# Linear attention's next to last tile: state updates ahead of the norm factors; norm vectors loaded later

### What does this kernel compute?

```python
h = rmsnorm(x, attn_norm_g)                      # x * rsqrt(mean(x*x) + eps) * g
(qa, ka, va, qi, ki, wi, qg, kg, vg, g_lr, g_out, qm, g_branch) = split_cols(h @ w_in)
# ... indexer, sparse attention, cross-attention into memory tokens ...
def step(S, xs):                                 # gated linear attention, per chunk
    qe_c, kd_c, v_c, dec_c, oi_c = xs
    o = oi_c + jnp.einsum('bihk,bhkv->bihv', qe_c, S)
    S = S * dec_c[..., None] + jnp.einsum('bjhk,bjhv->bhkv', kd_c, v_c)
    return S, o
o_g = rmsnorm(o_g, gla_out_norm_g).reshape(B, T, H_G * DV_G) * jax.nn.silu(g_out)
merged = gt[0] * (o_a @ w_branch_a) + gt[1] * (o_g @ w_branch_g) + gt[2] * (o_m @ w_branch_m)
x1 = x + merged @ w_out
y = x1 + hmoe(x1, ...)                           # 32 experts, two for each token
```

### Which lines change?

SyncE sends for g_x after the second tile of x instead of after the first. GpSimd builds all its masks before it sends for the norm vectors instead of after. At n = NT - 2 = 3 in linear attention's loop on VectorE, the state update of round 6 and the mask of tile 4 come ahead of the norm factors of tile 3; in the other turns they stay behind.

```diff
@@ sync: loads of x
             for t in range(NT):
                 sp.dma_start(xt[:, t, :], x_tile[t]).then_inc(X_IN[t], 16)
-                if t == 0:
+                if t == 1:
                     sp.dma_start(g_x, a["attn_norm_g"].partition_broadcast(P)).then_inc(gx_in, 16)
@@ vector: loop of linear attention
                     updated_s(2 * n - 1)
                     updated(n)
                     gla_gated(n - 1)
+                if n == NT - 2:
+                    updated_s(2 * n)
+                    masked(n + 1)
                 norms(n)
-                if n + 1 < NT:
+                if n + 2 < NT:
                     masked(n + 1)
                     updated_s(2 * n)
@@ gpsimd: the masks (22 of the 25 steps) ahead of the loads of the vectors
             band(ident, 1.0, [([[-1, P]], 0, 1), ([[1, P]], 0, -1)])
+            band(ones, 1.0, [])
+            for cum, suf, n in ((cum_p, suf_p, P // CHUNK), (cum_s, suf_s, B)):
+                ...
+            band(tri, 1.0, [([[1, P]], 0, -1)])
+            ...
             g.dma_start(g_mem, a["mem_norm_g"].partition_broadcast(P)).then_inc(g_norm_in, 16)
             ...
             g.dma_start(wga[RANK:RANK + 1, :], a["b_gla_gate_up"]).then_inc(gain_in, 16)
-
-            band(ones, 1.0, [])
-            ...
```

More of the change, by code:

```diff
@@ L2548, in _ @@
             band(ident, 1.0, [([[-1, P]], 0, 1), ([[1, P]], 0, -1)])
+            band(ones, 1.0, [])
+            for cum, suf, n in ((cum_p, suf_p, P // CHUNK), (cum_s, suf_s, B)):
+                w = P // n
+                band(cum, 1.0 / GATE_TEMP, [([[1, P]], 0, -1), ([[-w, n], [0, w]], 0, 1)])
+                band(suf, 1.0 / GATE_TEMP, [([[-1, P]], -1, 1)] + [([[w, n], [0, w]], w - 1, -1)] * (suf is suf_s))
+            band(tri, 1.0, [([[1, P]], 0, -1)])
+            band(before, 1.0, [([[1, P]], -1, -1)])
+            band(other, 0.0, [([[-TB, B], [0, TB]], 0, 1), ([[TB, B], [0, TB]], TB - 1, -1)], NEG)
+            band(bsel[:, :], 1.0, [([[-TB, B]], 0, 1), ([[TB, B]], TB - 1, -1)])
+            assert made[0] == N_CONST
             g.dma_start(g_mem, a["mem_norm_g"].partition_broadcast(P)).then_inc(g_norm_in, 16)
```

### What did one profiled run look like?

One profiled execution on the slowest core, in us unless ns is written; L12 is line 12 of the kernel. 1 busy time (PEld: TensorE's weight loads), 2 busy tenths in 40 slices (PEclk: granted clock), 3 DMA queues, 4 the chain that ended last, 5 costly groups with the idle time before them and its releaser, 6 DMA issues.

```text
span 1577.4 us, 17063 instructions
## 1 busy us (share of the span) xinstructions
PE 1473.8 (93%) x6538; PEld 866.5 (55%) x6538; DVE 648.2 (41%) x1735; ACT 326.7 (21%) x783; POOL 114.6 (7%) x175
## 2 busy tenths in 40 slices
PE   5999999998899999988999999999999996998777
PEld 3664555445467754456577644575566455555443
DVE  4425489304564441444445344334455144111014
ACT  3114210212210101124200011244410042222120
POOL 6000000111100000001000100010000001111100
PEclk9999999999899999999999999999999996999999
DMA  7521421110432425416222431022022938999998
GB/s 217 191 54 41 144 57 27 54 54 0 121 96 66 160 107 169 151 41 219 76 67 69 164 104 44 14 81 81 27 47 72 388 121 314 411 419 420 421 421 348
DMA packets 130929, 239.58 MB, mean 152 GB/s; under 512 B 13484, under 2 KB 91308, under 8 KB 115872
## 3 DMA queue, kind: packets, MB, share of 16 engines
q1 hardware_dynamic: 116864, 186.70, 33.2%
q0 software_dynamic: 13984, 51.77, 9.0%
HBM read 215.79 MB, written 28.74 MB: 155 GB/s over the span
## 4 chain that ended last, share of the span: by engine, by line
PE 83%; DMA 9%; DVE 5%; ACT 2%; issue 1%; POOL 0%; SPq 0%; POOLq 0%; DVEq 0%; ACTq 0%
PE ps L824 19%; PE ps L657 19%; PE ps L843 7%; PE ps L1352 4%; PE ps L1278 4%; DMA bulk<-in_w_exp_down 4%; PE ps L772 3%; PE ps L1375 3%; PE ps L751 2%; DMA arena<-in_w_exp_down 2%; PE ps L844 2%; PE ps L866 2%; PE ps L790 1%; PE ps L1219 1%; PE ps L1201 1%
## 5 line engine op out<-in xcount | busy, mean ns | idle before, releaser
L824 PE MATMUL ps<-bulk 128*128 128x512 f32 x688 | 302.3, 595 | 3.1 <-DVE mix L2133 1.5
L824 PEld LDWEIGHTS ps<-bulk 128*128 128x128 f32 x688 | 129.0, 191 | 156.8 <-issue 152.8
L657 PE MATMUL ps<-arena 128*128 128x320 f32 x496 | 138.2, 433 | 0.0
L843 PE MATMUL ps<-bulk 128*128 128x512 f32 x256 | 135.2, 610 | 0.0
L657 PEld LDWEIGHTS ps<-arena 128*128 128x128 f32 x496 | 94.2, 190 | 39.6 <-DVE arena L2103 0.5
L1352 PE MATMUL ps<-bulk,arena 128*64 128x256 f32 x624 | 85.0, 388 | 10.5 <-DMA bulk<-in_w_exp_gate 4.0
L657 PE MATMUL ps<-arena,bulk 128*128 128x320 f32 x312 | 88.5, 432 | 0.0
L844 PEld LDWEIGHTS ps<-bulk 128*128 128x128 f32 x256 | 48.6, 190 | 61.2 <-issue 61.2
L1352 PEld LDWEIGHTS ps<-bulk,arena 128*64 128x64 f32 x624 | 54.4, 140 | 37.6 <-issue 18.8
L657 PE MATMUL ps<-bulk 128*128 128x320 f32 x264 | 73.4, 433 | 0.9 <-ACT arena L1492 0.9
L1278 PE MATMUL ps<-bulk 128*128 128x512 f32 x160 | 70.6, 595 | 2.6 <-issue 2.6
(11 more groups left out here) (452 smaller groups left out, 2077.2 us busy)
## 6 DMA issues: line engine op xcount, KB each, us to landing
bulk<-in_w_in SPq DMA_DIRECT2D x48, 512.0 KB, 3.9
bulk<-in_w_exp_down SPq DMA_DIRECT2D x22, 1024.0 KB, 25.7
bulk<-in_w_exp_gate SPq DMA_DIRECT2D x20, 1024.0 KB, 28.6
bulk<-in_w_exp_up SPq DMA_DIRECT2D x19, 1024.0 KB, 22.4
bulk<-in_w_in SPq DMA_DIRECT2D x7, 2048.0 KB, 10.0
arena<-in_w_exp_up SPq DMA_DIRECT2D x13, 1024.0 KB, 28.3
arena<-in_w_exp_gate SPq DMA_DIRECT2D x12, 1024.0 KB, 23.7
arena<-in_w_exp_down SPq DMA_DIRECT2D x10, 1024.0 KB, 29.1
```

Of the source, the lines that this page charges most:

```text
L657: return [mm(dst, w[:, k, :], x[:, k, :], start=k == 0, stop=k == KH - 1) for k in range(KH)]
L824: last = mm(ps[4 + n % 2][:, :], lhs[:, k, tok:tok + P], ring[f % 2][:, k, :], start=k == 0, stop=k == KD - 1)
L843: mm(ps[b][:, 0:TP], tw[s][:, k, :], hT[:, k, 0:TP], start=k == 0, stop=k == KD - 1)
```

### What were the times without the change?

| | |
|---|---|
| median of 3 runs | 1577.04 us (1576.94 to 1578.58) |
| the profiled execution | 1579.12 us, span 1577.4 us |
| TensorE matmul busy | 1473.8 us, 93% |
| VectorE busy | 648.2 us, 41% |
| ScalarE busy | 326.7 us, 21% |
| GpSimd busy | 114.6 us, 7% |
| chain that ended last | PE 83%, DMA 9%, DVE 5%, ACT 2% |
| mean granted TensorE clock | 0.979 of full speed |

### What was predicted before the run?

The prediction took TensorE, 93% busy, to wait in two places: the opening, bound by the loads of x, and linear attention's fourth tile. 1577.0 - 2.5 - 4.5 = 1570.0 us, range 1566.0 to 1574.5.

### What happened to the run time?

The edit saved 0.57% of the run time.

Timed against each other, 20 runs each, the kernel took 1572.09 us (median; 1566.53 to 1577.82) and the kernel before 1582.2 us (1574.41 to 1589.12): a ratio of 0.9943, 95% interval [0.9928, 0.9959], so about 9.0 us faster (1582.2 x 0.0057), between 6.5 and 11.4. The two medians themselves lie 10.1 us apart; what follows goes by the ratio, to which the interval belongs. The profiled execution took 1575.41 us with a span of 1573.7 us.

The account below looks back on a forecast made before the run.

Parts of the forecast that it names:

- both places: TensorE's waits in the opening and in linear attention's fourth tile; time taken out of either should reach the end: 2.5 and 4.5 us.
- The opening: Start of the kernel, bound by the loads of x: last tile 2.5 us earlier, the first projection moving with it.
- the term for the vectors: Opening: vectors sent behind GpSimd's masks; only their bytes leave the front of the queue, 2.5 us for x's last tile.
- The second tile ahead of g_x: Opening: x's second tile, sent before the 512 KB g_x, reaches ScalarE some 3 us earlier than 9.52 us.
- Linear attention: Fourth tile: state update runs ahead of norm factors and mask; TensorE's product of 433.88 starts at about 429.4, 4.5 us saved.
- Nothing behind looks able to absorb it: Behind both places: the savings reach the end, since expert weights are requested as TensorE frees their places.
- The strongest way to a slower kernel: Vectors delay first weight slabs 5 us, later norm factors cost 4 us in the last tile: 1579 us; slower 0.04.

### Why was the prediction right, and where its sizes were off?

The main cause of the 9 us: two waits of TensorE got shorter, the one for the first tiles of x (4.3 us at the first projection) and the one for VectorE's state update in the fourth tile of linear attention (5.4 us up to the merge behind linear attention in the two profiles compared, 4.3 against the mildest profile of the old order). With the opening alone changed the kernel took 0.9977 of its time, with the order in linear attention alone 0.9975, with both 0.9943. The forecast of 7.0 us (1577.0 to 1570.0) named both places and the direction; the measured difference is 9.0 us (6.5 to 11.4). That the measured 1572.09 us lies only 2.1 us from the forecast time is partly luck: the kernel before, timed beside it, took 1582.2 us and not 1577.0, and the larger gain made up for it.

**The opening, forecast 2.5 us, measured 4.3.** The mechanism held: the first projection follows the last tile of x, which reached ScalarE at 11.90 us instead of 16.43, and the projection started at 23.09 instead of 27.38. What was mis-sized is the term for the vectors: the forecast gave the last tile 2.5 us because "only the vectors' bytes" leave the front of the queue. With g_mem left in front and only the eight small loads moved, the last tile came at 13.60 us, 2.83 us earlier; with all the vectors moved and g_x in its old place it came at 12.11, another 1.49. SyncE's queue by itself moved 0.81 MB in 2 us (from 10 to 12 us with the small loads gone). By that rate, as an estimate, the 0.52 MB of g_mem are worth 1.3 us, close to the 1.49 measured, and the 0.27 MB of the small loads 0.7 us, a quarter of the 2.83 measured. So the vectors cost more than their bytes, and the excess is in the small loads: with them beside it SyncE's queue moved 0.41 MB in those 2 us instead of 0.81.

The Trainium skill ("DMA: Bandwidth & Descriptors", section "Issuing engines are not separate DMA queues") says that loads issued by different engines run on the same 16 DMA engines and interleave. The trace agrees: in the first 10 us SyncE's queue moved 2.13 MB beside GpSimd's 0.52 MB, and 2.86 MB once GpSimd's was empty. The Trainium skill ("DMA: Bandwidth & Descriptors", section "Why small descriptors are slow (HBM only)") puts a fixed overhead on each packet. That doesn't explain the excess here: of the 416 packets on GpSimd's queue 208 had 2 or 4 KB and carried nearly all the bytes, and the times of the other 208 add up to 2.7 us over 16 engines, under 0.2 us each. Why the small loads cost so much more than their bytes stays open; each share rests on one profile, and the last tile came 0.25 and 0.65 us apart in pairs of profiles with the same opening.

**The second tile ahead of g_x, forecast 3 us for that tile.** That tile did come 3.7 us earlier, but it decided nothing. With g_x moved alone the second tile came 3.95 us earlier and the projection 0.96; with the vectors moved alone and g_x left in front, the projection started at 22.16, 5.2 us earlier. The forecast let the projection move with the last tile, and that was the right reading. The 22.16 us with the vectors alone aren't a better opening: the last tile came later there than after the whole change (12.11 us against 11.90), but the clock rose to full speed earlier (at 15.8 us against 21.8), so that the last three groups of transposes took 1.07 to 1.09 us each instead of mostly 1.94.

**Linear attention, forecast 4.5 us, measured 4.3 to 5.4.** The prompt state's product that had started at 433.88 us was forecast 4.5 us earlier and came 8.92 earlier, of which 4.17 had been won ahead of it (the gating in front of round 6 starts at 416.92 instead of 421.09): 4.75 of its own. At the merge, where the effect ends, it is 9.61 - 4.17 = 5.44. The sum of it: TensorE's wait for round 6 fell from 4.28 to 1.18 us (3.1); the stretch from round 7 to the merge ran at full clock, worth 12.16 - 8.56 = 3.6 us, as the kernel with the wait filled by idle products shows (8.56 us for the same stretch without any change of order); and 9.82 - 8.56 = 1.26 us were given back (9.82 us is the stretch after the change), because the norm factors now stand ahead of round 7's update and TensorE waits 1.21 us for it. The forecast foresaw this wait (it put that product behind an update that ends at about 429.3) and saw the lower clock, but sized the gain only up to that product's start and left out that the product itself would run faster (1.97 us instead of 2.65). The 3.6 us are the upper end: in the five profiles with the old order and the wait left empty the stretch took 10.99 to 12.16 us, so the lower clock cost 2.4 to 3.6 us, and the order gains 4.3 to 5.4. The forecast 4.5 lies in that range.

**"Nothing behind looks able to absorb it"** holds for the median but not for each execution. The strongest way to a slower kernel was that the vectors delay the weight slabs by 5 us and the later norm factors cost 4 us in the last tile. With the opening changed alone, all of the 3.5 us won at the projection were still there at 240 us, so no slab came late enough to matter; the norm factors cost the 1.26 us above. But of 9.6 us at the merge the profiled pair kept 3.7 at the end, since the profiled execution of the kernel after lost time in three stretches at a lower clock, each behind a wait, that the one before ran at full speed. The profiles of the kernel before, of g_x alone and of the small loads alone show none of the three, that with the wait filled the first, that of linear attention alone the first two, those of the opening alone and of the vectors alone all three. So the three profiles with all the vectors moved have all three stretches and the other five never do.

Over whole runs a lower clock after the change is not seen: the 20 runs of the kernel after had mean granted clocks of 0.977 to 0.984 (0.980 on average), 23 runs of the kernel before 0.972 to 0.983 (0.977). In the 20 runs of the kernel after, the fastest, 1566.53 us, had a mean granted clock of 0.984 and one of the slowest, 1577.63, of 0.977; time and clock go together over the 20 (correlation -0.87), which accounts for some three quarters of the spread between runs. The Trainium skill ("TensorE: Matmul & The Clock Gate", section "What's actually happening") says that the monitor behind the clock runs freely, not tied to the kernel's start, so that one kernel is granted differently from run to run. The runs agree in that the clock differs from run to run; none shows why. Whether the change makes these stretches more frequent stays open: eight profiles are too few, and the median keeps 9.0 us (6.5 to 11.4) of the 8.4 to 9.6 won by the merge.

### What carries over to other kernels?

When a wait is taken out of a stream that TensorE runs, price three things: the wait, the lower clock that can follow it, and the wait that the work moved behind now causes; here 3.1 us, 2.4 to 3.6 us, and 1.3 us given back. Ahead of a first load that everything hangs on, put nothing that isn't needed soon, and don't price small loads on another engine's queue by their bytes: here 0.27 MB of them cost about twice what 0.52 MB in one load did. Which tile to bring forward is decided by the one that the next stage waits for: here the last, not the second. And where the granted clock differs between executions, one pair of profiles can show half the gain: here 3.7 us of 9.0.

### What did the runs show of the hardware that wasn't expected?

- Eight small loads on GpSimd's queue, 260 KB in all, held up the last tile on SyncE's by 2.8 us; the 512 KB of g_mem by some 1.5 us. Nearly all the bytes of both went in packets of 2 and 4 KB.
- After a wait of 4.27 or 4.28 us TensorE came back at a lower clock in all five profiles that have it (1.62 to 2.08 us for a round that takes 1.13 at full speed). After waits of 1.76 to 2.36 us at one later place, in eight profiles, it came back four times at full speed and four times at 0.50, and the longest of these waits was followed by full speed: the length of the wait alone doesn't decide it.
- In the opening, groups of eight transposes took 1.94 us ahead of the clock's rise to full speed and 1.07 to 1.18 us behind it. The rise came at 15.8 to 26.7 us, depending on the execution. The record of the clock begins with it, so the 1.00 that the profile's table prints for the time ahead of it says nothing.
